# Two modulation pieces of a mixer and expert kernel, moved from the scatter and the value loop into the ranking stage

### What is the reference?

```python
mod = cond @ ada_w[l] + ada_b[l]                       # cond = silu(c): one row of 1024, ada_w: 1024 x 6144
sh1, sc1, g1, sh2, sc2, g2 = split(mod, 6)
...
x = layer_norm(ALPHA * x + g1 * y, ...)
h = x * (1.0 + sc2) + sh2
q = (h @ w_q), normalised per head; s1, s2 = q halves @ k1, k2
top 16 of s1, top 16 of s2, top 16 of their 256 sums   # per token and head: the ranking
act = gelu(x . u[e]);  y = sum_k g_k * act_k * v[e_k]  # the picked experts
x = layer_norm(ALPHA * x + g2 * y, ...)                # g2 is the vector that the change is about
```

### Which lines change?

Pieces 10 and 11 go into slots 1 and 2 of the weight buffer `wbuf`, which are free once the last query weights have been used. SyncE loads both (4 MB) after the store of tile 3, ahead of the `u` load of tile 8. VectorE sums piece 10 after `route(3)` and piece 11 after `route(4)`, and adds both to `row_gate` after `route(6)`. TensorE sums over partitions in two matmuls of 512 columns ahead of tile 24. The sums in the scatter and in the value loop, the eight blocks and the two late loads are gone, and what waited for the sums (`h_nat`, two loads, the row fetches) now waits for the stored residual or for the end of the scatter.

```diff
-GATE_BANKS = {4: 6, 5: 5}
+GATE_BANKS = {4: 6, 5: 5, 10: 2, 11: 3}
+LATE_SLOTS = {10: 1, 11: 2}
+AT_LATE = 6
...
+        late_ada = {j: piece_buf[:, slot] for j, slot in LATE_SLOTS.items()}
...
-            with sp.Fori(0, X_STORE) as i:
+            for s in range(RT):
+                load_u(0, s)
+                store_early(0, s)
+            sp.wait_ge(s_wtlo, NZ + 2 * H)
+            for j in LATE_SLOTS:
+                sp.dma_start(late_ada[j], ada_w[j]).then_inc(s_late[j], 16)
+            with sp.Fori(1, X_STORE) as i:
...
-            sp.wait_ge(s_xs, 16)
-            sp.dma_start(late_ada[0], ada_w[10]).then_inc(s_late[0], 16)
...
-            sp.wait_ge(s_scmm, 4 + SD // 4)
-            sp.dma_start(late_ada[1], ada_w[11]).then_inc(s_late[1], 16)
...
-            pool.wait_ge(s_part, 11)
+            pool.wait_ge(s_xs, 16)
             pool.tensor_tensor(h_nat[:, :].rearrange("p (k t) -> p k t", k=KD), h_hi[:, :, SD:].bitcast(F32),
...
-            with pe.Fori(1, T_TURN // RT) as i:
+            with pe.Fori(1, AT_LATE) as i:
+                for c in range(RT):
+                    expert_inputs(i, c, BANKS_RANK[c % GT], i * RT + (c - (GT - 1)))
+            pe.wait_ge(s_sev, 2 * H)
+            for j in LATE_SLOTS:
+                modulation(j)
+            with pe.Fori(AT_LATE, T_TURN // RT) as i:
...
+            pe.wait_ge(s_rowg, len(GATE_PIECES))
...
-            for n in range(GATE_ROWS * PER):
-                if 3 <= n < 11:
-                    pe.wait_ge(s_rowg, 2 + n - 2)
-                pair(n // PER, n % PER)
-                if 1 <= n < 9:
-                    late_gate_block(n - 1)
-            with pe.Fori(GATE_ROWS, LOOPS) as i:
+            for c in range(PER):
+                pair(0, c)
+            with pe.Fori(1, LOOPS) as i:
...
+            link = Chain(ve, s_cg).link
             for h in range(H):
                 route(h)
+                if h in (3, 4):
+                    partial_modulation(GATE_PIECES[h - 1])
+                if h == H - 2:
+                    add_gate_row(1)
...
-                if c in (1, 2):
-                    partial_modulation(11, range((c - 1) * KD // 2, c * KD // 2))
...
-                n = c - split
-                if n == 0:
-                    partial_modulation(10, range(KD // 2))
-                if n == 1:
-                    partial_modulation(10, range(KD // 2, KD))
-                    ve.wait_ge(s_part, 11)
+                if c == split:
+                    ve.wait_ge(s_xs, 16)
                     ve.memset(picked[:, :], 0.0).then_inc(s_zacc, 1)
```

More of the change, by code:

```diff
@@ L66 @@
 AT_GELU = 8
-GATE_ROWS = 3
 PICKS_AT = ((0, 0, 1, 1) + tuple(4 + c % 2 for c in range(PER, PER * AT_GELU))
@@ L272, in build @@
                     for a in (ARENA - 2 * S, ARENA - S))
-        late_ada = tuple(a.rearrange("p t d -> p (t d)").rearrange("p (k n) -> p k n", k=KD) for a in (xt, quad))
+        late_ada = {j: piece_buf[:, slot] for j, slot in LATE_SLOTS.items()}
         i1T, i2T, wTh, wTl = iT[:, :, 0], iT[:, :, 1], wThl[:, :, 0], wThl[:, :, 1]
@@ L304, in build @@
         s_last = [sem(f"last_gates_stored{n}") for n in range(PARTS)]
-        s_grow = sem("late_gate_block_summed")
-        s_late = [sem(f"late_ada_landed{n}") for n in range(2)]
+        s_late = {j: sem(f"late_ada_landed{j}") for j in LATE_SLOTS}
         s_tap = sem("last_tap_ready")
@@ L529, in _ @@
             load_gates(0, 0)
-            sp.wait_ge(s_part, 11)
+            sp.wait_ge(s_xs, 16)
             load_early(0, 0)
@@ L693, in _ @@
                 fetch(n)
-            pool.wait_ge(s_part, 12)
+            pool.wait_ge(s_scmm, 4 + SD // 4)
             for n in range(2, 2 * PICKS):
@@ L965, in _ @@
                 if n == AT_NATURAL + 1:
-                    act.wait_ge(s_part, 11)
+                    act.wait_ge(s_xs, 16)
                     for half in range(2):
@@ L1322, in _ @@
                             mm.then_inc(s_hnmm, 1)
[L1324 to L1329, removed]
             def values(w_of, v_of, t, half, first, last, cols_of=slice(0, DH), to=None):
@@ L1423, in partial_modulation @@
                     else:
-                        ve.wait_ge(s_late[j - GATE_PIECES[2]], 16)
+                        ve.wait_ge(s_late[j], 16)
                     if j >= 2:
                         ve.wait_ge(s_modmm, j - 1)
-                src_of = piece("ada", j) if j < GATE_PIECES[2] else late_ada[j - GATE_PIECES[2]]
+                src_of = late_ada[j] if j in LATE_SLOTS else piece("ada", j)
                 end = BY_VECTOR[j] if j < NSPLIT - 1 else KD
@@ L1442, in partial_modulation, with add_gate_row @@
                     last.then_inc(s_part, 1)
-            def add_gate_row():
-                ve.wait_ge(s_gatein, 16)
+            def add_gate_row(nth=0):
+                ve.wait_ge(s_gatein, 16 * (nth + 1))
                 for b in range(2):
-                    j = GATE_PIECES[b]
+                    j = GATE_PIECES[2 * nth + b]
                     ve.wait_ge(s_modmm, j + 1)
@@ L1882, in picks @@
                 done[0] += count
[L1884 to L1889, removed]
             def prepare(c):
                 n = PICKS_AT[c]
-                if 2 <= c < 10:
-                    add_late_gate_block(c - 2)
                 if c == AT_GELU * PER:
@@ L1909, in prepare @@
                 lo_w(c + 1)
-                if c in (1, 2):
-                    partial_modulation(11, range((c - 1) * KD // 2, c * KD // 2))
[L1913 to L1916, removed]
-                split_u(0, c)
-                n = c - split
-                if n == 0:
-                    partial_modulation(10, range(KD // 2))
-                if n == 1:
-                    partial_modulation(10, range(KD // 2, KD))
-                    ve.wait_ge(s_part, 11)
+            for c in range(split, T_EARLY + 2):
+                split_u(0, c)
+                if c == split:
+                    ve.wait_ge(s_xs, 16)
                     ve.memset(picked[:, :], 0.0).then_inc(s_zacc, 1)
@@ L1935, in gate_values @@
                 ve.wait_ge(s_v[j], 16 * (NGROUP // 2))
-                ve.wait_ge(s_rowg, 10)
+                ve.wait_ge(s_rowg, len(GATE_PIECES))
                 pair_v = v_raw[:, 2 * j:2 * j + 2, :]
```

### What does the profiler show before the change?

One profiled execution on the slowest core, in us unless ns is written; L12 is line 12 of the kernel. 1 busy time (PEld: TensorE's weight loads), 2 busy tenths in 40 slices (PEclk: granted clock), 3 DMA queues, 4 the chain that ended last, 5 costly groups with the idle time before them and its releaser, 6 DMA issues.

```text
span 1416.1 us, 20610 instructions
## 1 busy us (share of the span) xinstructions
PE 1396.2 (99%) x7477; PEld 1229.7 (87%) x7477; DVE 1207.8 (85%) x2017; ACT 598.2 (42%) x710; POOL 587.7 (42%) x406
## 2 busy tenths in 40 slices
PE   7999999999999999999999999999999999999998
PEld 6775588899999999988888888888888888888896
DVE  7898999999985999747888888888898888888888
ACT  3561273334336888734333333333333333333332
POOL 0100126669763000012445455544466556664604
PEclk8899999999999999999999999999999999999999
DMA  9934450024656899998999999999999999999971
GB/s 381 338 120 178 149 197 1 1 92 170 208 202 229 262 282 304 288 356 323 376 354 371 365 357 373 362 373 364 358 367 371 375 355 375 383 354 372 351 265 62
DMA packets 147200, 402.34 MB, mean 284 GB/s; under 512 B 11169, under 2 KB 78881, under 8 KB 132161
## 3 DMA queue, kind: packets, MB, share of 16 engines
q1 hardware_dynamic: 108560, 262.17, 51.7%
q0 software_dynamic: 38288, 139.08, 25.8%
q10 hardware_dynamic: 288, 0.29, 0.1%
HBM read 359.56 MB, written 41.94 MB: 284 GB/s over the span
## 4 chain that ended last, share of the span: by engine, by line
PE 93%; DVE 3%; DMA 1%; ACT 1%; issue 1%; POOL 0%; SPq 0%; DVEq 0%; ACTq 0%
PE bank L1055 28%; PE bank L1057 28%; PE bank L1056 28%; PE bank L1144 4%; PE bank L1299 2%; PE bank L1301 2%; DMA wbuf<-ada_w_dram 1%; PE bank L1229 1%; PE bank L1038 0%; PE bank L1019 0%; PE bank L1233 0%; DVE arena L1590 0%; POOL h_nat L686 0%; PE bank L1127 0%; PE bank L1118 0%
## 5 line engine op out<-in xcount | busy, mean ns | idle before, releaser
L1055 PE MATMUL bank<-h_lo,u_hi 128*128 128x384 f32 (+1 forms) x1276 | 444.0, 348 | 0.8 <-DVE h_lo L1482 0.7
L1057 PE MATMUL bank<-h_hi,u_hi 128*128 128x384 f32 (+1 forms) x1276 | 438.6, 344 | 0.0
L1056 PE MATMUL bank<-h_hi,u_lo 128*128 128x384 f32 (+1 forms) x1276 | 438.2, 343 | 0.0
L1057 PE MATMUL bank<-v_hi,w_hi 128*128 128x512 f32 x744 | 290.9, 391 | 0.0
L1056 PE MATMUL bank<-v_hi,w_lo 128*128 128x512 f32 x744 | 290.7, 391 | 0.0
L1055 PE MATMUL bank<-v_lo,w_hi 128*128 128x512 f32 x744 | 289.7, 389 | 0.3 <-DVE w_lo L1859 0.3
L1055 PEld LDWEIGHTS bank<-h_lo,u_hi 128*128 128x128 f32 x1276 | 240.2, 188 | 13.1 <-issue 2.6
L1056 PEld LDWEIGHTS bank<-h_hi,u_lo 128*128 128x128 f32 x1276 | 240.4, 188 | 10.7 <-issue 0.7
L939 ACT ACTIVATE v_hi<-v_raw 128x2048 fp32r<-128x2048 f32 x62 | 118.9, 1918 | 306.5 <-PE bank L1057 296.0
L1057 PEld LDWEIGHTS bank<-h_hi,u_hi 128*128 128x128 f32 x1276 | 240.1, 188 | 8.6
L1853 DVE TENSOR_TENSOR v_lo<-v_raw,v_hi 128x2048 fp32r<-128x2048 f32 x62 | 142.6, 2300 | 106.1 <-ACT v_hi L939 104.6
(11 more groups left out here) (275 smaller groups left out, 1790.4 us busy)
## 6 DMA issues: line engine op xcount, KB each, us to landing
v_raw<-vp_dram SPq DMA_DIRECT2D x64, 1024.0 KB, 7.1
u_raw<-ut_dram SPq DMA_DIRECT2D x68, 512.0 KB, 4.3
u_raw<-ut_dram SPq DMA_DIRECT2D x30, 1024.0 KB, 8.7
gate_in<-gates_dram SPq DMA_DIRECT2D x64, 384.0 KB, 7.1
wbuf<-ada_w_dram SPq DMA_DIRECT2D x6, 2048.0 KB, 10.4
early_dram<-arena SPq DMA_DIRECT2D x64, 192.0 KB, 2.5
gates_dram<-wbuf SPq DMA_DIRECT2D x12, 1024.0 KB, 7.5
gates_dram<-arena SPq DMA_DIRECT2D x12, 1024.0 KB, 8.1
```

What stands on the lines that cost most here:

```text
L1055: pe.matmul(out, a_hi, b_lo, start=(k == 0), stop=False)
L1056: pe.matmul(out, a_lo, b_hi, start=False, stop=False)
L1057: return pe.matmul(out, a_hi, b_hi, start=False, stop=(k == n - 1))
```

### What were the times without the change?

| what | value |
|---|---|
| median of three runs | 1417.08 us (1416.87 to 1417.56) |
| the profiled execution's own time | 1417.93 us |
| its span, first to last instruction | 1416.1 us |
| mean granted TensorE clock | 0.992 |
| TensorE busy | 99% of the span |
| VectorE busy | 85% |

### Did it help?

Run time went up by 0.81%.

The changed kernel takes 1428.35 us (median of four, 1426.67 to 1432.35) against 1417.32 of the kernel before (its three runs and a fourth): 0.81% slower, ratio 1.0081 (95% interval 1.006 to 1.0103). The forecast was 1425.0, with 1417 to 1429 as the range. The profiled execution is the longest of the four: 1432.35 us, span 1430.5. What follows accounts for its 14.4 us over the span of before; 4.0 of them are more than the median has.

The account below looks back on a forecast made before the run. TensorE, busy 99% of the span, was taken to bound the kernel. Terms -1.8 (`h_nat` wait), -1.8 (eight blocks), +10.0 (transposes), +1.6 (`h_nat` at the turn) gave +8.0 us; predicted 1425.0, range 1417.0 to 1429.0.

Parts of the forecast that it names:

- The turn: End of the ranking: VectorE 29.9 us late with 19.9 to spare, so TensorE starts the second table's transposes 10.0 us later.
- landing wait: VectorE in the ranking, after `route(3)`: waits from 316.11 until piece 10 lands at 323.6, 7.4 us.
- first sum: VectorE's sum of piece 10 in the ranking: 9.0 us, partly taking turns with GpSimd, against 6.0 alone.
- softmax: VectorE's softmax products in the ranking: their collisions fall away as GpSimd has finished its tiles, -2.0 us.
- second sum: VectorE's sum of piece 11 in the ranking: 14.0 us, all eight instructions colliding with GpSimd.
- TensorE's own delay: In the ranking: 2.5 us waiting at tile 8 plus 1.7 for two matmuls, taken in by the 10.0 at the transposes.
- `h_nat` at the turn: Scatter's first step: GpSimd does `h_nat` beside the one-hots, costing 1.6 us, bounds 0 and 1.9.
- The clock: Rival, 15%: idling before the turn's transposes drops TensorE's clock, costing 2.5 us more: +10.5 in all, 1427.6 us.
- The value loop: Eight blocks taken away give 1.8 us; VectorE's sums, adds and the two late loads cost TensorE nothing there.
- It fits: Rival, 17%: multiply-adds don't collide with GpSimd, VectorE 18.9 us late, under 19.9: +0.6, 1417.7 us, up to 1419.3.
- the gain: Rival, 8%: VectorE fits and tile 8's load is not held up: -1.9, 1415.2 us.
- GpSimd yields: Rival, 10%: VectorE keeps the port, each sum 6.0 us, GpSimd held and delaying `u_lo` by 4.2: +4.8, 1421.9 us.

Follow-up runs that it names:

- all mends: Changed kernel with sums one head later, the two loads four tiles apart, running sums in PSUM, `h_nat` at the scatter's end, row fetches held back: 1414.74 us.

### Why the forecast came out as it did

- **The turn: the mechanism is right, and the numbers are closer than they deserve.** VectorE 29.9 us late was forecast, 30.3 measured; the second table's transposes 10.0 us late, 10.3 measured. Term by term: landing wait 7.4 and 7.2; first sum 9.0 and 8.8; second 14.0 and 12.7; adds 1.5 and 1.3; softmax -2.0 and -2.0. A term was missing, some 2.3 us: the heads behind the sums took longer as well, the first of them 26.1 us (332.11 to 358.20) instead of 24.8, as GpSimd, now at other points of its tiles, met one of their two-operand instructions, which took 1.45 us instead of 0.35. It is luck that this makes good what the second sum was put too high. And the turn is a near tie: the runs with `h_nat` late and with the fetches held have the same ranking, VectorE was 27.4 and 28.7 us late in their profiles, and the transposes waited for nothing, which the prediction names as a sign of being wrong. There TensorE's own delay set the turn. The Trainium skill (SBUF — State Buffer, Who interferes with whom) says that a VectorE instruction with two inputs in SBUF contends with GpSimd's reads, and that one with at most one does not, outside the modes that use both ports. The multiply-adds agree: 1.66 us each beside GpSimd, 0.75 with the running sum in PSUM. The multiplication that opens a sum, with one input in SBUF, took 1.5 us beside GpSimd and 0.49 alone; in which mode it ran, no run shows.
- **What stands behind the turn: mis-sized.** TensorE's own delay was put at 2.5 + 1.7 = 4.2 us and counted as covered. It was 7.5: tile 8 landed at 330.8, not 330.3, so the wait is 3.1; 1.7 of half clock come behind it, and 0.9 from GpSimd's slowing. Covered it was, in the profiled execution; but it left a wait of 2.5 us at the transposes where some 5 were forecast, and this is why mending VectorE's lateness alone gives back 4.2 to 4.7 us and not ten.
- **`h_nat` at the turn: the first step that failed.** Forecast 1.6 (0 to 1.9), measured 3.1. With an early turn the wait is 1.8, as reckoned. With a late one the halves of tile 35, which before ended at 442.94, just as the one-hots began, meet them too: 1.1 more.
- **The clock: the second.** It was a rival at the transposes with +2.5, and no term of the sum. It fell, but behind tile 8 and the scatter's first step, and costs 2.4 us on the path there. At the transposes it held behind 2.1 us of waiting, and fell behind 10.6 in the run with the loads apart. The Trainium skill (TensorE: Matmul & The Clock Gate, HAM oscillation) says that waits for data bring the clock down; the windows agree behind waits of 1.8 to 10.6 us, though not behind every one of them (below).
- **The value loop: the third.** "Cost TensorE nothing there" held for what was taken away (the wait for `h_nat` gives 1.9, the blocks 1.8, as forecast), but in the profiled execution a new wait of 2.2 us came up.
- **The rivals.** *It fits* and *the gain* needed sums without collisions: refuted by 8.8 and 12.7 us. *GpSimd yields* needed sums of 6 us: refuted likewise. With the mends that make the sums fit, what the gain rival promised, 1415.2, comes about: 1414.7.

The sum of +8.0 is 3 us short of the median's +11.0 and 6.4 short of the profiled execution's +14.4: 0.3 at the turn, 1.5 at the one-hots, 2.4 of clock behind them, 2.2 in the loop. The other three executions have no profile, so which of these they lack isn't shown.

### What carries over to other kernels?

Spare time on an engine is spare only if the moved work costs there what it cost in its old place: price it by rows that have the same neighbour busy, and look at what a transfer moves back in its queue. An accumulation on VectorE beside a busy GpSimd does better in PSUM, where a bank is free: that made two sums of 8.8 and 12.7 us into 6.3 each. A wait of TensorE's costs more than its length when the clock falls behind it, and a mended wait may only be handed on to the next engine that is late, so mend all and take one out at a time.

### What was not expected of the hardware?

The clock behind a wait of like length is not always the same. In the kernel with all mends but that of `h_nat`, a wait of 1.81 us at the scatter's first step was followed by a granted clock of 0.57 over four us; in the runs with the sums later and in PSUM, 1.81 us at the same place were followed by no fall, as were the 1.84 us of the earlier trace rows. And a VectorE sum that GpSimd had held up at nearly every step (1.7 us each, 12.7 in all) slowed GpSimd as well: the two halves of a tile took 3.44 us beside it instead of 2.54.
